# Retention heads worked in couples, with their own PSUM banks, and a reordered delta rule

## The edit

The two heads of a couple are worked together: both decays, both products with v, then the norm, turning and gate of each. Turned outputs go to banks 1 and 4 of their own, not to bank 7; the gate product is written over the gate in `rgT`, not over `ro`; gate columns go to banks 6 and 7 in turn. The copies of the turned queries and keys are cut in four, one per bank, and the product that reuses the banks waits bank by bank. Part of the first gate product is put between the small beta and decay products. ScalarE's order in a couple is changed, with the rounding of the next weight unit at its end. In the delta rule the first product of queries and keys waits for the sums (`ss`) only; the row of cumulative decays is a transpose of `Gn` instead of a product with a triangle; and VectorE does the attention product before the start of the solve, and (in the first three passes) the convolution of v before it too.

```diff
--- before.py
+++ after.py
@@ -226,7 +226,7 @@
         ins.then_inc(w_used, 1)
         return ins
-    def unit_N(pe, u, bank, k0, nk, sh, sl, first, last, ready=None):
+    def unit_N(pe, u, bank, k0, nk, sh, sl, first, last, ready=None, free=None):
         pe.wait_ge(w_lo, u + 1)
         W, L = (x[:, u % 2, 0:nk * 512].rearrange("p (k c) -> p k c", k=nk) for x in (wh, wl))
@@ -236,6 +236,8 @@
             for t in range(NT):
                 a, b = sh[:, k0 + k, t * P:(t + 1) * P], sl[:, k0 + k, t * P:(t + 1) * P]
                 dst = PS[:, bank + t, :]
+                if free and k == 0:
+                    pe.wait_ge(free, t + 1)
                 nc.tensor.matmul(dst, a, W[:, k, :], start=first and k == 0, stop=False)
                 nc.tensor.matmul(dst, a, L[:, k, :], start=False, stop=False)
                 ins = nc.tensor.matmul(dst, b, W[:, k, :], start=False, stop=last and k == nk - 1)
@@ -1565,52 +1567,57 @@
             ins.then_inc(done, 1)
         turn_over(rq_set, 0, rq_T)
-        pe.wait_ge(rq_ev, 1)
-        unit_N(pe, u2 + 4, 0, 0, 4, h_hi, h_lo, True, False)
+        unit_N(pe, u2 + 4, 0, 0, 4, h_hi, h_lo, True, False, free=rq_ev)
         unit_N(pe, u2 + 5, 0, 4, 4, h_hi, h_lo, False, True)
         turn_over(rk_set, 4, rk_T)
-        pe.wait_ge(rk_ev, 1)
-        unit_N(pe, u2 + 6, 4, 0, 4, h_hi, h_lo, True, False)
+        unit_N(pe, u2 + 6, 4, 0, 4, h_hi, h_lo, True, False, free=rk_ev)
         unit_N(pe, u2 + 7, 4, 4, 4, h_hi, h_lo, False, True)
         pe.wait_ge(wb_lo_s, 1)
         pe.wait_ge(rv_ev, 1)
         narrow_product(wb_h, wb_l, PS[0:16, 0, :]).then_inc(ba_mm, 1)
+        pe.wait_ge(rv_ev, 2)
+        wide_mm(pe, 0, 6, 0, 3)
         pe.wait_ge(ba_cp, 1)
         for t in range(NT):
             ins = pe.transpose(PS[:, 1, 16 * t:16 * t + 16], baT[:, t * P:(t + 1) * P], ident[0:16, 0:16])
         ins.then_inc(ba_T, 1)
+        wide_mm(pe, 0, 6, 3, KD)
         pe.wait_ge(ba_ev, 1)
-        pe.wait_ge(rv_ev, 2)
         ret_scores(pe, 0)
-        wide_mm(pe, 0, 6, 0, KD)
...
+        for p in range(4):
+            even, odd, a, b = 2 * p, 2 * p + 1, 2 * p + 1, 2 * p + 2
+            if p:
+                pe.wait_ge(rg_ev, a - 1)
+            wide_mm(pe, a, 7, 0, 4)
+            ret_out(pe, even)
+            ret_out(pe, odd)
+            wide_mm(pe, a, 7, 4, KD)
+            ret_turn(pe, even)
+            if p == 0:
                 pe.wait_ge(p_g, 1)
-                nc.tensor.matmul(PS[:, 7, 0:32], upto[:, :], small[:, 32:64], start=True, stop=True)
...
+                nc.tensor.matmul(PS[:, 2, 0:32], upto[:, :], small[:, 32:64], start=True, stop=True)
+                nc.tensor.matmul(PS[:, 2, 32:64], ones[:, :], small[:, 32:64], start=True, stop=True).then_inc(p_G, 1)
+            pe.wait_ge(rg_ev, b - 1)
+            wide_mm(pe, b, 6, 0, 5)
+            ret_turn(pe, odd)
+            wide_mm(pe, b, 6, 5, KD)
+            if p < 3:
+                pe.wait_ge(r_y, odd + 1)
+                if p == 0:
+                    pe.wait_ge(p_Gn, 1)
+                ret_scores(pe, p + 1)
+        pe.wait_ge(rg_ev, KD)
+        wide_mm(pe, 9, 7, 0, KD)
+    def ret_out(pe, h):
+        pe.wait_ge(r_sT, h + 1)
+        for i in range(NT):
+            for j in range(i + 1):
+                c = off[j] + (i - j) * P
+                ins = nc.tensor.matmul(PS[:, 3 * (h % 2), i * P:(i + 1) * P], sT[:, h % 2, c:c + P],
+                                       rv[:, j, h * P:(h + 1) * P], start=j == 0, stop=j == i)
+        ins.then_inc(r_out, 1)
     def ret_scores(pe, p):
@@ -1623,10 +1630,8 @@
     def ret_turn(pe, h):
         pe.wait_ge(r_on, h + 1)
-        if h >= 1:
-            pe.wait_ge(r_y, h)
         for i in range(NT):
-            ins = pe.transpose(PS[:, 7, i * P:(i + 1) * P], ro[:, i, :], ident[:, :])
+            ins = pe.transpose(PS[:, 1 + 3 * (h % 2), i * P:(i + 1) * P], ro[:, i, :], ident[:, :])
         ins.then_inc(r_T, 1)
     def ret_act(act):
@@ -1644,10 +1649,12 @@
         act.activation(wb_h[:, :, :], wb_raw[:, :, :], ACT.Copy).then_inc(wb_hi_s, 1)
         rounds(act, u2 + 4, 2)
         act.wait_ge(rq_T, 1)
-        act.activation(rqT[:, :, :], PS[:, 0:4, :], ACT.Copy).then_inc(rq_ev, 1)
+        for k in range(4):
+            act.activation(rqT[:, k, :], PS[:, k, :], ACT.Copy).then_inc(rq_ev, 1)
         rounds(act, u2 + 6, 2)
         act.wait_ge(rk_T, 1)
-        act.activation(rkT[:, :, :], PS[:, 4:8, :], ACT.Copy, scale=PER ** -0.5).then_inc(rk_ev, 1)
+        for k in range(4):
+            act.activation(rkT[:, k, :], PS[:, 4 + k, :], ACT.Copy, scale=PER ** -0.5).then_inc(rk_ev, 1)
         rounds(act, u2 + 8, 1)
         act.wait_ge(w_used, u2 + 6)
         act.activation(rv[:, :, 0:512], PS[:, 0:4, :], ACT.Copy).then_inc(rv_ev, 1)
@@ -1662,38 +1669,47 @@
         act.activation(kdf, kdf, ACT.Ln, bias=one_c[:, :])
         act.activation(alog, alog, ACT.Exp).then_inc(p_ln, 1)
         act.wait_ge(diff_set, 1)
-        act.activation(dec[:, 0, :], diff[:, :], ACT.Exp, scale=loggam[0]).then_inc(r_dec, 1)
+        for h in range(2):
+            ret_decay(act, h)
         ret_gate_silu(act, 0)
-        for h in range(8):
-            if h:
-                ret_hi(act, h - 1)
-            if h == 1:
+        for p in range(4):
+            even, odd = 2 * p, 2 * p + 1
+            for h in (even, odd):
+                act.wait_ge(r_var, h + 1)
+                act.activation(stat[:, 32:36], stat[:, 32:36], ACT.Sqrt).then_inc(r_sd, 1)
+            ret_gate_silu(act, odd)
+            ret_hi(act, even)
+            if p < 3:
+                ret_decay(act, even + 2)
+                ret_decay(act, odd + 2)
+            if p == 1:
                 act.wait_ge(p_Gn, 1)
                 act.activation(bG, Gn, ACT.Exp)
                 act.activation(dlast, dlast, ACT.Exp)
                 act.activation(kdf, kdf, ACT.Exp).then_inc(p_eG, 1)
-            if h < 7:
-                act.activation(dec[:, (h + 1) % 2, :], diff[:, :], ACT.Exp, scale=loggam[h + 1]).then_inc(r_dec, 1)
-            act.wait_ge(r_var, h + 1)
-            act.activation(stat[:, 32:36], stat[:, 32:36], ACT.Sqrt).then_inc(r_sd, 1)
-            if h < 7:
-                ret_gate_silu(act, h + 1)
+            if p < 3:
+                ret_gate_silu(act, even + 2)
             else:
                 wide_out(act, 8, 6)
-            if h % 2 == 0:
-                rounds(act, u2 + 10 + h // 2, 1)
-        ret_hi(act, 7)
-        wide_out(act, 9, 6)
+            ret_hi(act, odd)
+            rounds(act, u2 + 10 + p, 1)
+        wide_out(act, 9, 7)
         rounds(act, U["merge2a"] + 1, 1)
+    def ret_decay(act, h):
+        if h >= 2:
+            act.wait_ge(r_sT, h - 1)
+        act.activation(dec[:, h % 2, :], diff[:, :], ACT.Exp, scale=loggam[h]).then_inc(r_dec, 1)
     def ret_gate_silu(act, h):
         act.wait_ge(*wide_done(h))
-        act.activation(rgT[:, h, :], PS[:, 6, :], ACT.Silu).then_inc(rg_ev, 1)
+        act.activation(rgT[:, h, :], PS[:, 6 + h % 2, :], ACT.Silu).then_inc(rg_ev, 1)
     def ret_hi(act, h):
         act.wait_ge(r_y, h + 1)
-        act.activation(yr_hi[:, h, :], ro[:, :, :].rearrange("p c v -> p (c v)"), ACT.Copy).then_inc(r_hi, 1)
+        act.activation(yr_hi[:, h, :], rgT[:, h, :], ACT.Copy).then_inc(r_hi, 1)
     def ret_dve(dve):
         rv4 = rot.rearrange("p (t h d) -> p t h d", t=NT, d=64)
@@ -1719,55 +1735,79 @@
         dve.wait_ge(p_ln, 1)
         dve_link(dve.scalar_tensor_tensor(gl, Gn, 0.0, kdf, ALU.max, ALU.add))
         dve.scalar_tensor_tensor(gl, gl, -1.0, alog.unsqueeze(1).to_broadcast([P, NT, 8]), ALU.mult, ALU.mult).then_inc(p_g, 1)
-        st6 = rstat[:, 0:24].rearrange("p (c s) -> p c s", c=NT)
...
+        for p in range(4):
+            even, odd = 2 * p, 2 * p + 1
+            dve.wait_ge(r_sc, p + 1)
+            for h in (even, odd):
+                dve.wait_ge(r_dec, h + 1)
+                if h >= 2:
+                    dve.wait_ge(r_out, h - 1)
+                z = scores_of(h)
+                for j in range(NT):
+                    c = slice(off[j], off[j] + wid[j])
+                    ins = dve.tensor_tensor(sT[:, h % 2, c], z[:, c], dec[:, h % 2, 0:wid[j]], ALU.mult)
+                ins.then_inc(r_sT, 1)
+                if h % 2 == 0 and h:
+                    ret_low(dve, h - 1)
+            ret_moments(dve, even)
+            ret_normed(dve, even)
+            ret_moments(dve, odd)
+            ret_gate(dve, even)
+            ret_normed(dve, odd)
+            ret_low(dve, even)
+            ret_gate(dve, odd)
+            if p == 0:
                 dve.wait_ge(p_G, 1)
-                dve_link(dve.tensor_copy(small[:, 64:96], PS[:, 7, 0:32]))
-                dve.tensor_copy(small[:, 160:192], PS[:, 7, 32:64])
-                dve_link(dve.tensor_tensor(small[:, 128:160], PS[:, 7, 32:64], small[:, 64:96], ALU.subtract))
+                dve_link(dve.tensor_copy(small[:, 64:96], PS[:, 2, 0:32]))
```

(82 more changed lines are left out.)

## What the kernel has to compute

```python
def second_block(x, ...):
    u = rmsnorm(h, g_mix)
    rq, rk, rv, rgate, dq, dk_, dv_, dz, db, da, gate_r, gate_d = split(u @ w_in)
    rq, rk = rotary(rq), rotary(rk) * RET_DK ** -0.5          # 8 heads of 64
    ro = retention_chunkwise(rq, rk, rv)                      # (q k^T * decay) v, 8 heads of 128
    ro = (ro - mean(ro)) * rsqrt(var(ro) + GN_EPS) * ret_norm_g
    y_ret = (silu(rgate) * ro) @ w_ret_br
    cq, ck, cv = split(silu(causal_dwconv([dq, dk_, dv_], dn_conv_w)))
    cq, ck = l2norm(cq), l2norm(ck)                           # 8 heads of 128
    g, beta = -exp(a_log) * softplus(da + dt_bias), sigmoid(db)
    do = gated_delta_chunkwise(cq, ck, cv, g, beta)           # chunks of 128; a triangular solve in each
    y_dn = (rmsnorm(do) * dn_norm_g * silu(dz)) @ w_dn_br
    h = h + (sigmoid(gate_r) * y_ret + sigmoid(gate_d) * y_dn) @ w_o
    ...                                                       # then a gated feed-forward
```

## Where the time went without the edit

| what | value |
|---|---|
| median of 3 runs | 2395.45 us |
| the profiled execution's own time | 2393.49 us |
| its span in the trace | 2391.7 us |
| TensorE busy | 2282.9 us, 95% |
| VectorE busy | 997.3 us, 42% |
| ScalarE busy | 844.0 us, 35% |
| GpSimd busy | 917.1 us, 38% |
| granted TensorE clock, mean | 0.987 of full |

### Profiler output for the unedited kernel

How to read it: one execution, slowest core, us unless ns; L and a number is a source line. 1 busy time by engine, 2 the same in 40 slices (tenths; PEclk the granted TensorE clock), 3 DMA queues, 4 the chain that set the end, 5 groups by cost and what they waited for, 6 DMA issues and landing times.

```text
span 2391.7 us, 30165 instructions
## 1 busy us (share of the span) xinstructions
PE 2282.9 (95%) x12138; PEld 1830.2 (77%) x12138; DVE 997.3 (42%) x1510; ACT 844.0 (35%) x848; POOL 917.1 (38%) x508
## 2 busy tenths in 40 slices
PE   7999999989999999999999999999999999999997
PEld 5888887766656778888877777787878777788786
DVE  6311104645753351110080622545454646877602
ACT  4322213447544342222243632332323244333312
POOL 3444443333312444544443243323232333454343
PEclk9999999999999999999999999999999999999999
DMA  4323323334322323222222122212121142323222
GB/s 128 105 88 105 88 92 89 88 53 66 80 93 80 112 82 106 89 95 95 90 89 88 36 84 94 80 53 72 54 72 53 51 135 89 101 92 97 70 92 75
DMA packets 162138, 203.37 MB, mean 85 GB/s; under 512 B 12204, under 2 KB 116983, under 8 KB 162039
## 3 DMA queue, kind: packets, MB, share of 16 engines
q1 hardware_dynamic: 155264, 197.16, 27.3%
q10 hardware_dynamic: 6775, 4.80, 0.7%
HBM read 191.45 MB, written 10.49 MB: 84 GB/s over the span
## 4 chain that ended last, share of the span: by engine, by line
PE 79%; DVE 11%; ACT 4%; issue 3%; POOL 1%; ACTq 0%; DMA 0%; DVEq 0%; POOLq 0%
PE PS L212 22%; PE PS L213 21%; PE PS L214 21%; PE PS L239 2%; PE PS L240 2%; PE PS L241 2%; POOL wl L203 1%; DVE h_lo L355 1%; PE PS L2030 1%; PE PS L1082 1%; DVE xT L686 1%; PE PS L2039 1%; DVE norm L399 1%; PE PS L2042 1%; PE PS L1178 1%
## 5 line engine op out<-in xcount | busy, mean ns | idle before, releaser
L203 POOL TENSOR_TENSOR wl<-raw,wh 128x1024 fp32r<-128x1024 f32 x336 | 844.0, 2528 | 1364.1 <-ACT wh L192 1364.1
L212 PE MATMUL PS<-h_hi,wh 128*128 128x512 f32 x1696 | 680.6, 401 | 10.1 <-POOL wl L203 3.7
L213 PE MATMUL PS<-h_lo,wh 128*128 128x512 f32 x1696 | 663.8, 391 | 0.0
L214 PE MATMUL PS<-h_hi,wl 128*128 128x512 f32 x1696 | 663.8, 391 | 0.0
L192 ACT ACTIVATE wh<-raw 128x2048 fp32r<-128x2048 f32 (+1 forms) x214 | 333.0, 1557 | 795.0 <-PE PS L214 733.0
L212 PEld LDWEIGHTS PS<-h_hi,wh 128*128 128x128 f32 x1696 | 320.8, 189 | 92.3 <-issue 14.3
L214 PEld LDWEIGHTS PS<-h_hi,wl 128*128 128x128 f32 x1696 | 320.3, 189 | 68.2
L213 PEld LDWEIGHTS PS<-h_lo,wh 128*128 128x128 f32 x1696 | 320.9, 189 | 62.4 <-issue 1.3
L212 PE MATMUL PS<-act_hi,wh 128*128 (+1 forms) x528 | 209.2, 396 | 4.5 <-POOL wl L203 3.1
L214 PE MATMUL PS<-act_hi,wl 128*128 (+1 forms) x528 | 208.8, 395 | 0.0
L213 PE MATMUL PS<-act_lo,wh 128*128 (+1 forms) x528 | 208.8, 395 | 0.0
(11 more groups left out here) (448 smaller groups left out, 2884.9 us busy)
## 6 DMA issues: line engine op xcount, KB each, us to landing
raw<-in_w_in_dram SPq DMA_DIRECT2D x96, 512.0 KB, 4.7
raw<-in_w_up_dram SPq DMA_DIRECT2D x82, 512.0 KB, 4.8
raw<-in_w_down_dram SPq DMA_DIRECT2D x132, 256.0 KB, 2.8
raw<-in_w_gate_dram SPq DMA_DIRECT2D x42, 512.0 KB, 4.0
raw<-in_w_in_dram SPq DMA_DIRECT2D x16, 256.0 KB, 3.6
raw<-in_w_out_dram SPq DMA_DIRECT2D x16, 256.0 KB, 2.8
raw<-in_w_ret_br_dram SPq DMA_DIRECT2D x8, 512.0 KB, 4.5
gates<-stage SPq DMA_DIRECT2D x16, 256.0 KB, 5.5
```

Source lines behind the costliest of these rows:

```text
L203: ins = nc.gpsimd.tensor_tensor(wl[:, slot, part], raw[:, slot, part], wh[:, slot, part].bitcast(F32), ALU.subtract)
L212: nc.tensor.matmul(dst, sh, mh, start=start, stop=False)
L213: nc.tensor.matmul(dst, sh, ml, start=False, stop=False)
L214: return nc.tensor.matmul(dst, sl, mh, start=False, stop=stop)
```

## Forecast, written ahead of the run

TensorE, busy 95% of the span, was taken to bound the kernel. Delta rule 20 us plus retention 8.5 less seam 7 gave 21.5 us, 23 with some clock: 2372 us, range 2362 to 2386.

## On the chip

New time over old: 0.9876, so faster.

The changed kernel takes 2366.43 us (median of 4 runs, 2361.34 to 2369.45) against 2395.64 us before (4 runs): a ratio of 0.9876, 95% interval 0.9855 to 0.9897, 29.2 us less. The prediction was 2372 us.

A forecast was written before the change was run, and what follows sets the result against it.

The forecast's parts named there:

- TensorE bounds the kernel, and only its idle time and the clock can be won: Whole kernel: TensorE is busy 95% of the span, so only its idle time and the slower clock after it can change.
- Three waits of the delta rule go, 20 us: Delta rule: TensorE's waits for turning v (10.6 us), the attention product (about 5.0 of 6.7) and scaled keys (4.4) go.
- The sum added the waits as if each were won by itself: Whole kernel: the waits' savings were added, 20 us in the delta rule plus 8.5 in retention, less 7 at the seam.
- The transposed decay row costs what the product did: Delta rule: forming the decay row by a transpose costs the same as by the product, so no gain.
- In the fourth pass the gain at the attention product turns into a longer wait for the solve: Delta rule, pass 4: the wait for the attention product becomes a longer wait for the start of the solve.
- The retention stage gains 8.5 us: Retention: waits for turned queries and keys shrink from 2.1 to about 0.8 us each, others go; 8 to 9 us.
- The seam to the product with w_ret_br costs 7 us: After retention: the first unit's later rounding makes TensorE wait 2.6 us, then 4.5 us more for the next low part.
- A little clock comes back, 1.5 us: Where waits go, some clock returns (0.98 granted in the first delta passes), taking the gain from 21.5 to 23 us.
- The other side: Couples' longer VectorE chain stalls TensorE, seam stalls lower the clock: 35 us lost against 23 won, 2407 us; slower given 0.02.

## Looking back

### Why the prediction was right, and where it missed

**The main cause.** The kernel got 29.2 us faster (2395.6 to 2366.4 us). By the traces 24.9 us lie in the first three passes of the delta rule, which went from 352.3 to 327.4 us. What decides there is the place of v's convolution on VectorE: with it alone put back behind the start of the solve, the three passes took 348.9 us and the kernel 2393.0 us, almost the time before. TensorE then waited 6.0 us in each pass before it could turn v, against 0.9 us with the early convolution and 3.6 us in the kernel before. The convolution does not do it alone, though: how much the attention product, which moved ahead with it, adds to its worth was not tried.

**The number was met in part by luck.** The forecast was 23 us less, the result 29.2. The forecast took 20 us from waits in the delta rule; TensorE's idle time there fell by only 15.0 us (20.9 to 4.8 in three passes, 8.2 to 9.2 in the fourth). What filled the gap, and more, was TensorE's busy time: 9.0 us less in the three passes, from the cheaper decay row (2.7 us, forecast at nothing) and the clock (forecast at 1.5 us in all).

**TensorE bounds the kernel, and only its idle time and the clock can be won: right, with one omission.** TensorE was idle for 21 us of the three passes and then for 5. But its own work also got less, which the prediction did not count (16 matmuls for the decay row became 8).

**Three waits of the delta rule go, 20 us: the right waits; 18.9 us of them went, and 4.5 us came back as a longer wait for the solve in the fourth pass.** The waits for the attention product (6.7 us) and for the scaled keys (4.4 us) went to nothing. That for the turning of v fell by 7.8 us, from 10.6 to 2.8, where the prediction took all of it. The reason is VectorE: the convolution now runs while GpSimd makes a low part and scales the queries, and its eight operations took 10.3 us instead of 5.2 (the first two 3.94 instead of 0.88 us). In the kernel before it was the start of the solve and the attention mask that ran beside GpSimd (the mask 3.41 us, after the change 1.23). So the attention product came 7.4 us earlier in pass 1 (42.6 to 35.2 us behind the pass's first convolution), not the forecast 4: 2.2 us of it are this shorter mask. In passes 1 to 3 VectorE was busy 183.5 instead of 173.9 us. The Trainium skill, "SBUF — State Buffer", section "SBUF: two separate sides", says that VectorE and GpSimd share a pair of ports, and that between a GpSimd operation and a VectorE operation in a 2-port mode or with two SBUF inputs (these against a GpSimd operation that reads SBUF), whichever starts first holds the pair for a whole instruction. The trace agrees with such a lock: each of the first two operations started inside one of GpSimd's and ended 0.3 us behind its end (1499.85 behind 1499.57, and 1502.39 behind 1502.10 us).

**The sum added the waits as if each were won by itself: right only because all were removed together.** They lie on one chain. With the convolution late, the earlier keys, the cheaper row and the earlier attention product were worth 3.4 us together in three passes. With the convolution and the attention product early, the keys and the row alone were worth 5.1 us: put back together, the three passes took 332.5 us instead of 327.4.

**The transposed decay row costs what the product did: wrong.** The product is issued as 16 matmuls in a pass and took 1.95 us, the transpose as 8 and took 1.04 us, at 275 and 272 ns for one. That is 0.9 us a pass less work. Put back alone it cost only 1.2 us over three passes, because the wait for the turning of v shrank by 1.9 us at the same time. The Trainium skill, "TensorE: Matmul & The Clock Gate", "Part 4: PE-mode transpose", has a transpose as a matmul with a mode switched on and the identity as one operand; the trace agrees in so far as one lasts as long as a 128-column matmul here (272 against 275 ns).

**In the fourth pass the gain at the attention product turns into a longer wait for the solve: right in kind, mis-sized.** The wait grew by 4.5 us, from 1.9 to 6.4. 1.7 us of it are the wait that moved. Another 2.0 us come from VectorE, whose operations for the attention product and the start of the solve took 13.7 us instead of 11.7, again beside GpSimd. The pass took 98.9 us instead of 98.1, but the same code took up to 101.8 us in other runs, so whether the pass lost or won is open.

**The retention stage gains 8.5 us: mis-sized, it gained 11.1.** From its first mark to TensorE's last gate product it took 211.0 us before (1192.3 to 1403.3) and 199.9 after (1188.6 to 1388.5). The waits came out as forecast: of 10.2 us only those for the turned queries and keys were left, 0.9 us each instead of 2.1, so 8.4 us went. The term left out is TensorE's busy time, 3.0 us less (197.8 to 194.9). 1.7 us of it are the clock: behind the old wait for the turned keys TensorE ran at a granted clock of 0.79 for 8 us; behind the new, shorter one it ran at 1.00. The other 1.3 us are not traced.

**The seam to the product with w_ret_br costs 7 us: right, 6.8.** The prediction had a first wait of 2.6 us and a second of 4.5. Both were 2.44 us. Between them the first unit took 13.0 us where it takes 11.1, since TensorE fell to a granted clock of 0.57 over 4 us (near 1.2 of 2.4 GHz) behind the first wait; those 1.9 us came off the second wait, which ends with GpSimd's masks either way. With ScalarE's rounding of the first unit of `w_ret_br` moved ahead of its copy of the last gate product but one, one wait of 1.4 us was left and the stage took 248.1 instead of 253.5 us; four launches, at 2366.1 us, do not show it. The whole retention stage with this product kept 4.3 us of its 11.1; with the new retention stage and the old delta rule the kernel took 2392.1 us, against 2396.0 before.

**A little clock comes back, 1.5 us: right in sign, too small by several times.** In the first pass before, eight matmuls behind the 3.55 us wait for the turning of v followed each other at 0.43 instead of 0.23 us, 1.6 us for one wait. Over three passes 24.9 us were won, of which 7.8, 5.1 and 3.3 us are the waits and 2.7 us the row; the 6.0 us left are, by remainder, this clock, with three such spells at 4.8 us, and the restarts behind the waits. The 1.7 us of the retention stage come on top.

**The other side** (VectorE's longer chain in the couples stalls TensorE) did not come about: no wait for a product with v, a turning of the heads or a gate is left in the retention stage. Of its second half, the clock pulled down at the seam, 1.9 us came, and the wait behind it took them in.

### What to carry to other kernels

Waits that follow each other on one chain are not to be added: find the last link that TensorE meets, and ask what each earlier saving does to the wait there. Moving an operation of VectorE earlier also moves it against GpSimd's; look at what GpSimd does in the new place and price the operation by its time beside it. When a stage is shortened, check the seam behind it: a rounding placed at the end of the last couple gave back 6.8 of 11.1 us.

### What the runs showed of the hardware

- A wait of TensorE does not always cost its clock. Behind the wait of 2.08 us for the turned queries the matmuls went on at full pace; behind one of the same length for the turned keys, 26 us later, the granted clock was 0.79 over 8 us; behind 2.44 us at the seam it was 0.57 over 4 us, and behind the second wait of 2.44 us there, 15 us later, it was 1.00 over 8 us; behind the waits of 0.9 us it stayed at 1.00.
- Stages with the same instructions differ from one execution to the next by up to 5 us, and the granted clock with them (471.2 and 476.2 us for the part behind the delta rule, 0.92 and 0.88 over its last 60 us), while passes 1 to 3 of the delta rule agree within 0.4 us for the same code (352.3 and 351.9 us with the old, 327.4, 327.7 and 327.7 with the new). Pass 4 does not: 98.1 and 101.9 us with the old code, 98.9, 101.2 and 101.8 with the new. For effects under 5 us here the trace of a stage is a better measure than four launches only where other runs show that stage to be steady.
- Two operations of VectorE that take 0.88 us together took 3.94 us beside GpSimd, while GpSimd's own pair grew only from 4.7 to 4.94 us. Beside the operations that lay there before, GpSimd paid more: 5.32 us for such a pair, and 3.34 us for the scaling of the queries, 2.59 beside the convolution.
